# Two layers of 16384 small experts: gathered rows, or all experts with a bank of choices

**Trace summary.** The page is one execution under the profiler, slowest core; times in us unless marked ns, Lnnn a source line. Parts: engine busy times, 40 slices in busy tenths (PEclk is TensorE's granted clock), DMA queues, the critical chain, the costliest instruction groups (busy, mean ns, idle before and its releaser), DMA issues. The chain is left out here.

```text
span 2714.2 us, 29086 instructions
## 1 busy us (share of the span) xinstructions
PE 2403.0 (89%) x10699; PEld 1562.3 (58%) x10699; DVE 1922.2 (71%) x4112; ACT 627.8 (23%) x1798; POOL 683.8 (25%) x698
## 2 busy tenths in 40 slices
PE   7999999999999999999998878877978789877776
PEld 6974559947984689588554424634536445432222
DVE  5886648777787577835788876677887868864444
ACT  2001211001001210000233333332333433332222
POOL 1110101000100011000353444344444444443332
PEclk9999999999999999999999999988999889999999
DMA  9885936865884298684899999999999999999997
GB/s 384 339 331 200 362 124 265 334 236 201 314 330 168 99 340 328 254 325 189 356 422 421 421 421 419 421 403 416 417 418 420 420 412 411 421 398 421 422 421 325
DMA packets 120532, 931.73 MB, mean 343 GB/s; under 512 B 15133, under 2 KB 16565, under 8 KB 20422
## 3 DMA queue, kind: packets, MB, share of 16 engines
q0 software_dynamic: 94032, 670.65, 61.0%
q1 hardware_dynamic: 26358, 259.23, 23.9%
HBM read 928.74 MB, written 1.09 MB: 343 GB/s over the span
## 5 line engine op out<-in xcount | busy, mean ns | idle before, releaser
L1464 PE MATMUL psF<-ring,p_diag 128*128 128x512 f32 x1792 | 866.7, 628 | 242.3 <-ACT p_diag L1924 242.3
L2894 DVE SCALAR_TENSOR_TENSOR ring<-ring,h 128x1024 f32<-128x1024 f32 x512 | 621.2, 1224 | 346.5 <-DMA ring<-in_peer_uv_dram,lamt 343.5
L751 POOL DMA_INDIRECT ring<-in_peer_uv_dram,lamt x512 | 591.0, 1154 | 964.5 <-PE psF L1464 760.0
L1464 PEld LDWEIGHTS psF<-ring,p_diag 128*128 128x128 f32 x1792 | 337.5, 198 | 701.2 <-ACT p_diag L1924 358.5
L1063 PE MATMUL psR<-hT,ring 128*128 128x256 f32 x1280 | 282.9, 379 | 0.0
L1063 PEld LDWEIGHTS psR<-hT,ring 128*128 128x128 f32 x1280 | 240.1, 190 | 31.0
L1915 ACT ACTIVATE small<-small 128x2 f32<-128x2 f32 x255 | 51.8, 203 | 820.1 <-DVE ring L2894 819.9
L579 POOL DMA_DIRECT2D mring<-in_mod_t_dram x80 | 42.9, 536 | 494.6 <-DVE mring L2193 494.6
L1924 ACT ACTIVATE p_diag<-ident,small 128x128 f32<-128x128 f32 x446 | 158.2, 395 | 8.3
L1918 ACT ACTIVATE small<-small,gout 128x1 f32<-128x1 f32 x510 | 122.3, 287 | 8.4
L579 POOL DMA_DIRECT2D M<-in_mod_t_dram x40 | 21.3, 533 | 401.1 <-DVE M L2193 371.2
(11 more groups left out here) (414 smaller groups left out, 3273.9 us busy)
## 6 DMA issues: line engine op xcount, KB each, us to landing
ring<-in_gu_t_dram SPq DMA_DIRECT2D x44, 2048.0 KB, 11.7
mring<-in_mod_t_dram POOLq DMA_DIRECT2D x80, 1024.0 KB, 7.2
M<-in_mod_t_dram POOLq DMA_DIRECT2D x40, 1024.0 KB, 7.8
ring<-in_down_t_dram SPq DMA_DIRECT2D x20, 2048.0 KB, 10.2
mring<-in_tail_w_dram SPq DMA_DIRECT2D x40, 1024.0 KB, 9.4
ring<-in_conv_in_t_dram SPq DMA_DIRECT2D x12, 2048.0 KB, 8.4
ring<-in_gla_in_t_dram SPq DMA_DIRECT2D x6, 2048.0 KB, 9.5
ring<-in_out_t_dram SPq DMA_DIRECT2D x6, 2048.0 KB, 8.6
```

Of the source, the lines that this page charges most:

```text
L751: pool.indirect_dma_start(out=pair(n % PAIRS), out_offset=None, in_=rows, in_offset=bass.IndirectOffsetOnAxis(ap=s_idx[:, c:c + 1], axis=0 ...
L1464: ins = pe.matmul(psF[:, b, f * HALF:(f + 1) * HALF], p_diag[:, n % PAIRS, :], row_v(n % PAIRS)[:, f * HALF:(f + 1) * HALF], start=(i == 0 ...
L2894: dve.scalar_tensor_tensor(row_u(c), row_u(c), 1.0, h[:, b, :], ALU.mult, ALU.mult, accum_out=p_dots[:, c:c + 1]).then_inc(dot_done, 1)
```

**Old kernel.**

| what | value |
|---|---|
| time, median of 3 runs | 2718.53 us (2716.65 to 2719.03) |
| span of the profiled execution | 2714.2 us |
| TensorE matmuls (PE) busy | 2403.0 us (89%) |
| weight loads (PEld) busy | 1562.3 us (58%) |
| VectorE (DVE) busy | 1922.2 us (71%) |
| ScalarE (ACT) busy | 627.8 us (23%) |
| GpSimd (POOL) busy | 683.8 us (25%) |
| read from HBM | 928.74 MB, 343 GB/s over the span |

**Computes.**

```python
def ada_mod(c, w, b):
    m = jax.nn.silu(c) @ w + b
    shift, scale, gate = jnp.split(m, 3, axis=-1)
    return shift[:, None, :], 1.0 + scale[:, None, :], 1.0 + gate[:, None, :]
...
def peer_ffn(h, w_q, sub_keys, u, v):
    B, S, D = h.shape
    T = B * S
    hc = h.reshape(T // PEER_CHUNK, PEER_CHUNK, D)

    def chunk(xc):
        q = (xc @ w_q).reshape(PEER_CHUNK, PEER_HEADS, 2, PEER_HALF)
        s = jnp.einsum('thpd,pnd->thpn', q, sub_keys).astype(jnp.float32)
        sv, si = lax.top_k(s, PEER_TOPK)
        cand_s = (sv[:, :, 0, :, None] + sv[:, :, 1, None, :]).reshape(
            PEER_CHUNK, PEER_HEADS, PEER_TOPK * PEER_TOPK)
        cand_i = (si[:, :, 0, :, None] * PEER_KEYS + si[:, :, 1, None, :]).reshape(
            PEER_CHUNK, PEER_HEADS, PEER_TOPK * PEER_TOPK)
        top_s, pos = lax.top_k(cand_s, PEER_TOPK)
        idx = jnp.take_along_axis(cand_i, pos, axis=-1)
        g = jax.nn.softmax(top_s, axis=-1).astype(xc.dtype)
        act = jax.nn.gelu(jnp.einsum('td,thkd->thk', xc, u[idx]), approximate=False)
        return jnp.einsum('thk,thkd->td', g * act, v[idx])

    return lax.map(chunk, hc).reshape(B, S, D)
...
def second_block(x, c, ada_w, ada_b, ln_g, ln_b, conv_w_in, conv_w, conv_w_out,
              attn_w_qkv, attn_lambda, attn_subln_g, attn_w_o,
              peer_w_q, peer_sub_keys, peer_u, peer_v):
    for i in range(DEPTH):
        j = i // N_MIXERS
        shift, scale, gate = ada_mod(c, ada_w[i, 0], ada_b[i, 0])
        h = x * scale + shift
        if i % N_MIXERS == 0:
            f = short_conv_mixer(h, conv_w_in[j], conv_w[j], conv_w_out[j])
        else:
            f = diff_attention(h, attn_w_qkv[j], attn_lambda[j], attn_subln_g[j],
                               attn_w_o[j], lambda_init_fn(i))
        x = layer_norm(DEEPNORM_ALPHA * x + gate * f, ln_g[i, 0], ln_b[i, 0])
        shift, scale, gate = ada_mod(c, ada_w[i, 1], ada_b[i, 1])
        h = x * scale + shift
        f = peer_ffn(h, peer_w_q[i], peer_sub_keys[i], peer_u[i], peer_v[i])
        x = layer_norm(DEEPNORM_ALPHA * x + gate * f, ln_g[i, 1], ln_b[i, 1])
    return x
```

**Modification.** Nothing is gathered. Expert n is written as (first key, second key); a tile holds the 128 experts with the same second key, one first key in a partition. For each expert layer all 64 pairs of `u` tiles and all 64 pairs of `v` tiles are loaded, 1 MB a pair. TensorE multiplies each `u` tile with all 256 tokens, ScalarE writes Gelu of it into a bank in SBUF: 128 partitions, 128 tiles, 256 tokens, with the tokens innermost. The choices stay as they were, except that first and second key are kept apart. They are turned so that a choice is a partition; then, for eight tokens at a time (a group), VectorE compares them with a row of counts, which makes two one-hot matrices of a token (one of them scaled by the weights), and one matmul for each token gives its 128 x 128 matrix of weights. VectorE multiplies that into the bank along the tiles of each token, so that elements follow each other at a distance of 256 floats (`mix_group`); for tiles that aren't there yet, ScalarE writes the weights to the same places, and VectorE multiplies when the tile comes (`mix_pair`). At last TensorE multiplies the bank with the `v` tiles. Queries, expert layers and attention follow each other; in the first expert layer the choice of the first two heads of the first block stands within the convolution, as before. The first 28 pairs of `u` tiles come ahead of the groups, the other 36 between them.

The diff, cut to its core (the attention and the queries are rewritten for both blocks of tokens at once, with the same operations):

```diff
+TILES = NK
+TILE_PAIRS = TILES // 2
+FIRST_PAIRS = 28
+CHOSEN_PAIR = 14
+GROUP = 8
+GROUPS = T // GROUP
+UV_HOMES = 4
+AHEAD = 3
...
+def pairs_at(g):
+    return FIRST_PAIRS + g * (TILE_PAIRS - FIRST_PAIRS) // GROUPS
...
+    tiles = big[:, 0:TILES * T].rearrange("p (j t) -> p j t", t=T)
...
+    uv_home = [mring_second, pdiag_brow[:], M_flat[:, 0:2048], h[:].rearrange("p b n -> p (b n)")]
+    slots_of = [M_flat[:, 2048 + 2048 * i:4096 + 2048 * i].rearrange("p (t s n) -> p t s n", t=GROUP, s=2) for i in range(2)]
+    seen = M_flat[:, 2048:4096].rearrange("p (b n) -> p b n", b=TB)
...
+        def load_uv(n):
+            if n >= UV_HOMES:
+                uv_done(n - UV_HOMES)
+            sp.dma_start(uv_home[n % UV_HOMES], a["uv_t"][n // (2 * TILE_PAIRS), n % (2 * TILE_PAIRS)])\
+                .then_inc(uv_loaded[n % UV_HOMES], 16)
...
-        for n in range(4 * NSLOT):
-            if n % 32 == 0:
-                pool.wait_ge(idx_ready, CHOSEN[n // 32] if n < TB * NSLOT else n // 32 + 1)
-            if n in (0, 2):
-                pool.wait_ge(unit_full, front_units - 1 + n // 2)
-            elif n in (4, 6):
-                pool.wait_ge(w_used, outputs[conv7.w + 7 + (n - 4) // 2])
-            if n >= PAIRS and shared(n - PAIRS):
-                pool.wait_ge(v_added, by_vector(n - PAIRS + 1))
-            elif n >= PAIRS:
-                pool.wait_ge(v_used, by_tensor(n - PAIRS + 1))
-            c = n % (TB * NSLOT)
-            pool.indirect_dma_start(
-                out=pair(n % PAIRS), out_offset=None, in_=rows,
-                in_offset=bass.IndirectOffsetOnAxis(ap=s_idx[:, c:c + 1], axis=0),
-            ).then_inc(pair_loaded[n % PAIRS], 16)
...
-            for i in range(GROUP * g, GROUP * g + GROUP):
-                n = phase * NSLOT + i
-                if shared(n):
-                    continue
-                pe.wait_ge(diag_ready, by_tensor(n + 1))
-                for f in range(2):
-                    ins = pe.matmul(psF[:, b, f * HALF:(f + 1) * HALF], p_diag[:, n % PAIRS, :],
-                                    row_v(n % PAIRS)[:, f * HALF:(f + 1) * HALF],
-                                    start=(i == 0), stop=(i == NSLOT - 1), skip_group_check=True)
-                ins.then_inc(v_used, 1)
...
+        def tile_pair(p, c):
+            w = have_uv().rearrange("p (s k n) -> p s k n", s=2, k=KD)
+            ps = psR[:, c % 4, :]
+            if 4 <= c < FIRST_PAIRS + 4:
+                pe.wait_ge(tile_stored, FIRST_PAIRS * p + c - 3)
+            elif c >= 4:
+                pe.wait_ge(tile_mixed, (TILE_PAIRS - FIRST_PAIRS) * p + c - FIRST_PAIRS - 3)
+            for s in range(2):
                 for k in range(KD):
...
+                    ins = pe.matmul(ps[:, s * T:(s + 1) * T], w[:, s, k, :], hT[:, k, :], start=(k == 0), stop=(k == KD - 1))
+            ins.then_inc(tile_full, 1)
+            uv_taken.next()
...
+        def group(p, g):
+            pe.wait_ge(slots_built, GROUPS * p + g + 1)
+            if g < 2:
+                pe.wait_ge(chosen_stored, TB * p + g + 1)
+            else:
+                pe.wait_ge(group_stored, GROUPS * p + g - 1)
+            slots = slots_of[g % 2]
+            for t in range(GROUP):
+                ins = pe.matmul(psF[:, g % 2, t * P:(t + 1) * P], slots[:, t, 0, :], slots[:, t, 1, :], start=True, stop=True)
+            ins.then_inc(group_full, 1)
+        def value_pair(p, c, blocks, last):
+            w = uv_home[(2 * TILE_PAIRS * p + TILE_PAIRS + c) % UV_HOMES].rearrange("p (s n) -> p s n", s=2)
+            for s in range(2):
+                j = 2 * c + s
+                for b in blocks:
+                    for f in range(2):
+                        ins = pe.matmul(psF[:, b, f * HALF:(f + 1) * HALF], tiles[:, j, b * P:(b + 1) * P],
+                                        w[:, s, f * HALF:(f + 1) * HALF], start=(j == 0), stop=(j == TILES - 1),
+                                        skip_group_check=True)
+            if last:
+                ins.then_inc(value_used, 1)
+            return ins
+        def experts(p):
+            for c in range(FIRST_PAIRS):
+                if c == CHOSEN_PAIR:
+                    turn_chosen(p, 0)
+                tile_pair(p, c)
+            turn_chosen(p, 1)
+            for g in range(GROUPS):
+                group(p, g)
+                for c in range(pairs_at(g), pairs_at(g + 1)):
+                    tile_pair(p, c)
+            pe.wait_ge(tile_stored, FIRST_PAIRS * (p + 1))
+            pe.wait_ge(group_stored, GROUPS * (p + 1))
+            for c in range(TILE_PAIRS):
+                if c >= FIRST_PAIRS:
+                    pe.wait_ge(tile_mixed, (TILE_PAIRS - FIRST_PAIRS) * p + c - FIRST_PAIRS + 1)
+                have_uv()
+                uv_taken.next()
+                if c < TILE_PAIRS - 3:
+                    value_pair(p, c, range(TB), True)
+                if c == 2:
+                    pe.wait_ge(tile_mixed, (TILE_PAIRS - FIRST_PAIRS) * (p + 1))
+                    late_row(row_second, late_col(10 if p else 8, 2))
+                if c == 6:
+                    pe.wait_ge(gate_copied, 2 * p + 1)
+                    if p:
+                        late_row(row_first, ln_col[:, 2, 0, :])
+                        late_row(row_second, ln_col[:, 2, 1, :])
+                    else:
+                        late_row(row_second, ln_col[:, 0, 0, :])
+            for b in range(TB):
+                for c in range(TILE_PAIRS - 3, TILE_PAIRS):
+                    ins = value_pair(p, c, (b,), b == TB - 1 and c < TILE_PAIRS - 1)
+                ins.then_inc(experts_summed, 1)
...
+        def tile_pair(p, c, done):
+            ps = psR[:, c % 4, :].rearrange("p (s t) -> p s t", s=2)
+            dst = tiles[:, 2 * c:2 * c + 2, :]
+            act.wait_ge(tile_full, TILE_PAIRS * p + c + 1)
+            if done < T:
+                ins = act.activation(dst[:, :, done:], ps[:, :, done:], ACT.Gelu)
+            if done:
+                act.activation(ps[:, :, 0:done], ps[:, :, 0:done], ACT.Gelu).then_inc(tile_gelu, 1)
+            else:
+                ins.then_inc(tile_stored, 1)
...
+        def group(p, g, j0):
+            act.wait_ge(group_mixed, GROUPS * p + g + 1)
+            act.activation(tiles[:, j0:, g * GROUP:(g + 1) * GROUP].rearrange("p j t -> p t j"),
+                           psF[:, g % 2, :].rearrange("p (t j) -> p t j", t=GROUP)[:, :, j0:], ACT.Copy)\
+                .then_inc(group_stored, 1)
+        def experts(p):
+            for c in range(FIRST_PAIRS):
+                if c == CHOSEN_PAIR - 1:
+                    chosen_exp(p, 0)
+                if c == CHOSEN_PAIR + 1:
+                    store_chosen(p, 0)
+                tile_pair(p, c, 0)
+            chosen_exp(p, 1)
+            store_chosen(p, 1)
+            for g in range(GROUPS):
+                group(p, g, 2 * pairs_at(g))
+                for c in range(pairs_at(g), pairs_at(g + 1)):
+                    tile_pair(p, c, GROUP * (g + 1))
+            copy_gate(gate_row, 7 if p else 1)
...
+        def build(p, g):
+            if g == 0:
+                dve.wait_ge(chosen_stored, TB * p + 1)
+            if g == GROUPS // 2:
+                dve.wait_ge(chosen_stored, TB * p + 2)
+            if g >= 2:
+                dve.wait_ge(group_full, GROUPS * p + g - 1)
+            b, first = divmod(g * GROUP, P)
+            tokens = slice(first, first + GROUP)
+            slots = slots_of[g % 2]
+            link(dve.tensor_tensor(slots, count.unsqueeze(1).unsqueeze(1).to_broadcast([P, GROUP, 2, P]),
+                                   ijT[b][:, :, tokens].rearrange("p s t -> p t s").unsqueeze(3).to_broadcast([P, GROUP, 2, P]),
+                                   ALU.is_equal))
+            dve.tensor_tensor(slots[:, :, 0, :], slots[:, :, 0, :], gT[b][:, tokens].unsqueeze(2).to_broadcast([P, GROUP, P]),
+                              ALU.mult).then_inc(slots_built, 1)
+        def mix_group(p, g, j0):
+            dve.wait_ge(group_full, GROUPS * p + g + 1)
+            part = tiles[:, 0:j0, g * GROUP:(g + 1) * GROUP].rearrange("p j t -> p t j")
+            dve.tensor_tensor(part, part, psF[:, g % 2, :].rearrange("p (t j) -> p t j", t=GROUP)[:, :, 0:j0], ALU.mult)\
+                .then_inc(group_mixed, 1)
+        def mix_pair(p, c, done):
+            dve.wait_ge(tile_gelu, (TILE_PAIRS - FIRST_PAIRS) * p + c - FIRST_PAIRS + 1)
+            part = tiles[:, 2 * c:2 * c + 2, 0:done]
+            dve.tensor_tensor(part, part, psR[:, c % 4, :].rearrange("p (s t) -> p s t", s=2)[:, :, 0:done], ALU.mult)\
+                .then_inc(tile_mixed, 1)
+        def experts(p):
+            for b in range(TB):
+                for j in range(1 if p == b == 0 else 0, 4):
+                    choose(p, b, j)
+                    if b and j == 0:
+                        weigh(0)
+            dve.wait_ge(counted, 1)
+            build(p, 0)
+            weigh(1)
+            build(p, 1)
```

(234 more changed lines are left out.)

944 lines of the change are left out of this document (307 added, 637 removed).

**Estimate beforehand.** It took the gathers to bound the old kernel, and TensorE's passes and VectorE's choices and groups, not DMA, the new one. 1300 + 565 + 120 + 590 + 12 = 2587 us; predicted 2585 us, between 2530 and 2680 us.

**After the run.** New time over old: 1.2976, so slower.

The kernel takes 3525.63 us (median of 4 runs, 3521.64 to 3527.65) against 2717.59 us before (2714.86 to 2719.03). The ratio is 1.2976, with a 95% interval of 1.2958 to 1.2995: 30% slower. The profiled execution took 3521.64 us, its span is 3519.9 us.

A forecast was written before the change was run, and what follows sets the result against it.

The forecast's parts named there:

- the price of a matmul: Expert passes on TensorE, per layer: 1024 matmuls at 221 ns are 226 us, 512 at 458 ns are 235 us.
- tail of the first layer, from 1300 us: First expert layer after 1300 us, with choices, groups and values in series: about 565 us.
- attention alone: Attention between the expert layers, no longer hidden beside the gathers: estimated at 120 us.
- second layer, with queries: Second expert layer, with choices, groups and values in series: about 590 us.
- end: What follows the second expert layer: 12 us.
- The products with `u` were to be hidden: First 28 tile pairs (99 us) run beside the choices; in the groups, TensorE's 5 us stays under VectorE's 6 us.
- the choices had been put at: VectorE's choices per layer: about 18 us for two heads, 144 us for eight; seven heads in the first layer.
- Both passes need longer than their loads: Expert passes: TensorE's 226 and 235 us per layer exceed the loads, about 320 us for both, so DMA sets no time.
- 6 us a group, against 5 us on TensorE: 32 groups of eight tokens per layer: VectorE sets the time at 6 us a group, 192 us.
- The gathers bound the kernel before: From about 1300 us to the end, DMA is full at 415 GB/s over 1390 us; TensorE and VectorE wait.
- The price of VectorE's group: Per group: one-hots 3.5 us, tile pairs 0.5 us, bank 0.9 us, allowed up to twice that; 6 us in all.
- The way to a slower kernel that was named: Bank walk at five times the ordinary rate, 3 us more in each of 64 groups: about 2780 us; slower 0.08.

**Why the prediction was wrong.**

**The main cause.** The change replaces gathering 128 experts for each token by multiplying all 16384 experts with every token, in float32, and TensorE needs 905.5 us for the products with `u` and 900.9 us for those with `v`, 1806 us in both layers. The whole tail had taken about 1414 us before (1300 to 2714 us), bound by gathers (DMA share 0.99). In the six stretches of the expert layers after the change, 1895 us long, TensorE stands still for under 1% of the time. With only the arithmetic of these two passes changed from float32 to bfloat16 (less precise), and loads, bank, choices and order as they are, the kernel took 2511.91 us in one run instead of 3525.63 us.

**The step that failed** is the price of a matmul. The prediction said "1024 matmuls with 256 columns at 221 ns [...] are 226 us, and 512 matmuls with 512 columns at 458 ns [...] are 235 us" for each layer. The durations are nearly right (221 and 440 ns were measured), but they are those of records in the trace, and a float32 matmul of the code stands there as two: 4096 records for 2048 matmuls of `u`, 2048 for 1024 of `v`. Per layer the passes take 452 and 450 us. With half of the products of both passes left out, that is with the number of records priced, the kernel took 2655.03 us, 2.25% less than the kernel before and inside the 2530 to 2680 us of the prediction. The profile before would have told it. It has this row of the sum of the gathered `v` rows:

```profile
L1464 PE MATMUL psF<-ring,p_diag 128*128 128x512 f32 x1792 | 866.7, 628 | 242.3 <-ACT p_diag L1924 242.3
```

That is 1792 records, where the code does two matmuls for each of 448 rows (512 less the 64 that VectorE adds), 896.

| term of the sum, us | predicted | measured | with half of the products left out |
|---|---|---|---|
| tail of the first layer, from 1300 us | 565 | 1008 (to 2308) | 572 (to 1872) |
| attention alone | 120 | 184 (2308 to 2492) | 185 (1872 to 2057) |
| second layer, with queries | 590 | 1018 (2492 to 3510) | 584 (2057 to 2641) |
| end | 12 | 10 | 12 |
| sum with the 1300 us ahead | 2587 | 3520 | 2653 |

In the sum only the `v` pass stood with its own time. The products with `u` were to be hidden, 28 pairs of tiles beside the choices and 36 beside VectorE's work on the groups, and at twice the price they were not. For each layer the `v` pass took 442 us instead of 235 us, and the groups 310 us instead of 192 us. What comes before the groups took about 260 us, where the choices had been put at 126 us (first layer) and 144 us. (Choices, groups and `v` pass add up to 553 and 571 us; the 12 and 19 us more in the prediction's 565 and 590 us have no source there.) With as many records as were priced, both layers came out within 7 us of the prediction. That closeness is in part luck: there the stretch ahead of the groups was longer than the choices as priced (160 and 175 us), the groups were shorter than 192 us (183 and 185 us), and the `v` pass shorter than 235 us (229 and 224 us). What is then left of the error is the attention, 65 us.

**What followed from it.** "Both passes need longer than their loads" held by far more than was said: the DMA share was 0.34 to 0.49 in these stretches. "6 us a group, against 5 us on TensorE" had the two engines the wrong way round. TensorE took 8.7 us a group, two matmul records for each token and 32 for a pair of tiles, and VectorE waited.

**A second term that was off** is the attention. Its 120 us was an estimate worked out from no row. It took 184 us after the change, and 185 us with half of the products of the expert layers left out. TensorE was busy for 150.85 of the 184 us. Its last projection, too, has 64 records for 32 float32 matmuls; how much of the 64 us comes from that is not shown.

**What was right.** The gathers bound the kernel before, and they are gone. The price of VectorE's group was right: building the one-hots took 2.28 and 1.23 us, and the bank's walk 1.75 us on average, about twice the ordinary rate, which is what the prediction had allowed. It had allowed that without a row at such a distance, so that it came out is in part luck. The Trainium skill says on "SBUF — State Buffer", under Specifications (TRN2), that an access wants two hits in a 16-byte line for full bandwidth and pays for every change of line. The trace agrees, with 1748 ns at a distance of 1024 bytes and 904 ns with neighbours.

**The way to a slower kernel that was named** was the wrong one. It was the walk at five times the ordinary rate, which would have given 2780 us. With the walk taken over neighbouring elements, the operation fell to 904 ns and the time was 3524.29 us, 1.3 us from the 3525.63 us of the change. The rival that should have been there is the arithmetic at twice its price: 128 times as many experts as chosen ones, for a kernel whose TensorE was already busy for 1133 of the 1390 us from 1300 to 2690 us.

**What to carry to other kernels.**

Before a duration is multiplied by a number of matmuls from the code, count the records of a known loop in the trace against its matmuls: here a float32 matmul gives two for one. A dense product that replaces a sparse gather is a trade of DMA time for TensorE time, and here the type of its operands decided it: the same scheme was 808 us slower than the kernel before in float32 (3525.63 against 2717.59 us) and 202 us faster with bfloat16 operands, which are less precise (2511.91 us in one run, against 2714.19 us). An access that looks slow, and is, costs nothing while its engine waits for another: the walk along the bank took 1.9 times as long as one over neighbours, and without that the time was the same within 1.3 us.

**What the runs showed of the hardware.**

A float32 matmul cost 3.8 times a bfloat16 one in dense stretches: 432 against 113 ns for 256 columns, by the spacing of pairs of tiles, at a granted clock of 1.00 in both. The bfloat16 operands here were read from every second 16-bit element, and the matmuls still went by at that rate. The Trainium skill says on "FP8 and Floating Point Precision", under TensorE Precision Notes, that true float32 takes four passes through the array. The ratio of 3.8 agrees with that; in the trace a float32 matmul stands as two records, not four.

A float32 transpose on TensorE stands as one record, so a count by records has to keep the two apart. In the kernel with half of both passes left out, eight transposes of the code that stand together within the `v` pass are one row of eight:

```profile
1653.62 1.04 PE L1446 MATMUL psR<-ident,small 128*128 128x128 f32 x8
```

A VectorE multiplication of float32 along a distance of 1024 bytes in its SBUF operand and its result, with the other operand from PSUM, took 1124 to 2367 ns for 448 to 992 elements, 2.3 ns an element by the difference of the two; with neighbours the mean of the same 64 operations was 904 instead of 1748 ns.
